# Who adds the first three gated blocks to the residual in the first output projection

**Profile.** The page is one execution under the profiler, slowest core; times in us unless marked ns, Lnnn a source line. Parts: engine busy times, 40 slices in busy tenths (PEclk is TensorE's granted clock), DMA queues, the critical chain, the costliest instruction groups (busy, mean ns, idle before and its releaser), DMA issues.

```text
span 2215.1 us, 26076 instructions
## 1 busy us (share of the span) xinstructions
PE 2127.2 (96%) x9598; PEld 1696.6 (77%) x9598; DVE 1509.8 (68%) x1659; ACT 953.0 (43%) x1232; POOL 165.6 (7%) x227
## 2 busy tenths in 40 slices
PE   6999997789899999999999999999999999999998
PEld 3448885567778788888888888887887878888887
DVE  4769868878777655555555555589878888865554
ACT  3025447533544344334444455434443444444443
POOL 2000021100000000000000008041102000000000
PEclk9999998999999999999999999999999999999999
DMA  9999971579688765567666566565544655557654
GB/s 380 416 366 355 363 264 39 172 273 355 228 278 271 256 190 189 191 194 214 190 187 191 194 206 214 171 180 167 171 146 158 187 174 180 184 182 247 187 190 152
DMA packets 223263, 490.19 MB, mean 221 GB/s; under 512 B 15322, under 2 KB 17728, under 8 KB 221872
## 3 DMA queue, kind: packets, MB, share of 16 engines
q1 hardware_dynamic: 218080, 467.20, 64.0%
q0 software_dynamic: 4112, 17.16, 2.2%
q10 hardware_dynamic: 960, 4.35, 0.5%
HBM read 482.35 MB, written 6.29 MB: 221 GB/s over the span
## 4 chain that ended last, share of the span: by engine, by line
PE 78%; DVE 9%; DMA 8%; ACT 2%; issue 2%; POOL 0%; DVEq 0%; SPq 0%; ACTq 0%; PEldq 0%; POOLq 0%
PE psum L568 72%; DMA ring<-in_w_ada 5%; DVE w_lo L1869 3%; DMA raw<-in_w_gate 2%; DVE acc L1891 1%; ACT w_hi L1245 1%; DMA raw<-in_w_out 1%; PE psum L965 1%; DVE acc_b L1891 1%; PE psum L1005 1%; PE psum L525 1%; PE psum L773 1%; DVE turned L1891 1%; PE psum L1214 0%; PE psum L1017 0%
## 5 line engine op out<-in xcount | busy, mean ns | idle before, releaser
L1869 DVE TENSOR_TENSOR w_lo<-raw,w_hi 128x1024 fp32r<-128x1024 f32 x666 | 819.6, 1237 | 564.9 <-ACT w_hi L1245 554.2
L1245 ACT ACTIVATE w_hi<-raw 128x1024 fp32r<-128x1024 f32 (+1 forms) x666 | 701.2, 1056 | 988.4 <-PE psum L568 844.1
L568 PE MATMUL psum<-w_hi,x_hi 128*128 128x512 f32 (+1 forms) x1920 | 760.5, 396 | 18.1 <-DVE w_lo L1869 17.9
L568 PE MATMUL psum<-w_lo,x_hi 128*128 128x512 f32 (+1 forms) x1920 | 748.3, 390 | 0.0
L568 PE MATMUL psum<-w_hi,x_lo 128*128 128x512 f32 (+1 forms) x1920 | 747.4, 389 | 0.0
L568 PEld LDWEIGHTS psum<-w_hi,x_hi 128*128 128x128 f32 x1920 | 362.1, 189 | 103.2 <-DVE w_lo L1869 18.4
L568 PEld LDWEIGHTS psum<-w_lo,x_hi 128*128 128x128 f32 x1920 | 361.8, 188 | 75.9
L568 PEld LDWEIGHTS psum<-w_hi,x_lo 128*128 128x128 f32 x1920 | 362.5, 189 | 72.7 <-issue 1.0
L568 PE MATMUL psum<-w_hi,f_hi 128*128 128x512 f32 x352 | 137.7, 391 | 0.0
L568 PE MATMUL psum<-w_lo,f_hi 128*128 128x512 f32 x352 | 137.1, 389 | 0.0
L568 PE MATMUL psum<-w_hi,f_lo 128*128 128x512 f32 x352 | 137.0, 389 | 0.0
(11 more groups left out here) (382 smaller groups left out, 1801.8 us busy)
## 6 DMA issues: line engine op xcount, KB each, us to landing
raw<-in_w_in SPq DMA_DIRECT2D x264, 512.0 KB, 4.3
ring<-in_w_ada SPq DMA_DIRECT2D x140, 512.0 KB, 6.3
raw<-in_w_gate SPq DMA_DIRECT2D x88, 512.0 KB, 3.7
raw<-in_w_up SPq DMA_DIRECT2D x88, 512.0 KB, 3.8
raw<-in_w_down SPq DMA_DIRECT2D x88, 512.0 KB, 3.9
raw<-in_w_out SPq DMA_DIRECT2D x64, 512.0 KB, 4.1
raw<-in_w_ada SPq DMA_DIRECT2D x52, 512.0 KB, 4.5
raw<-in_w_branch SPq DMA_DIRECT2D x48, 512.0 KB, 4.2
```

The source lines that it names most:

```text
L568: last = pe.matmul(pair(b)[:, a, 0:width], x[:, k, cut], w[:, s, kk, 0:width], start=(u == 0 and kk == 0 and n == 0), stop=(u == units - 1 ...
L1245: act.activation(w_hi[:, s, :, 0:width], raw[:, r, :, 0:width], ACT.Copy).then_inc(hi_ready, 1)
L1869: dve.tensor_tensor(w_lo[:, s, :, 0:width], raw[:, r, :, 0:width], w_hi[:, s, :, 0:width].bitcast(F32), ALU.subtract).then_inc(raw_used, 1)
```

**Old kernel.**

- median of 3 runs: 2219.17 us (2214.31 to 2219.79)
- the profiled execution: 2216.86 us, of which the span of the trace is 2215.1 us
- PE busy: 2127.2 us, 96% of the span
- DVE busy: 1509.8 us, 68%
- ACT busy: 953.0 us, 43%
- POOL busy: 165.6 us, 7%
- mean granted PE clock: 0.987 of full speed

**Reference program.**

```python
mix = jnp.concatenate([a_out, b_out], axis=-1) @ w_out[l]
x = x + gt1 * mix
h2 = rms_norm(x, g_norm2[l]) * (1 + sc2) + sh2
```

**Patch.** For blocks 0 to 2, DVE only multiplies by the gate, and raises the new semaphore `gated_set`. GpSimd waits for `x1` once, then for `gated_set`, adds `xn` to `x1` for each of the three blocks, and raises `x1_block` after each. Block 3 stays on DVE, which now waits for `x1` and for GpSimd's three blocks ahead of it. Nothing changes on ACT, PE or SP, nor in the order of the letters.

```diff
+        gated_set = sem("gated_set")
...
-            def add_gated(b, beyond, signal=True):
+            def add_gated(b, beyond, signal=True, by_pool=False):
...
                 dve.tensor_tensor(xn[:, :, cut], pair(p), gate, ALU.mult).then_inc(pair_taken[p], 1)
                 pl.step("block")
                 dve.wait_ge(pair_taken[p], (pl.n["block"] + 1 - p) // 2 + 1)
+                if by_pool:
+                    dve.sem_inc(gated_set, 1)
+                    return
                 link(dve.tensor_tensor(x1[:, :, cut], x1[:, :, cut], xn[:, :, cut], ALU.add))
...
                 work(seg[4 if b == 0 else 0:8])
-                if b == 1:
-                    dve.wait_ge(x1_in, 16)
                 if b > 0:
-                    add_gated(b - 1, seg[:8].count("g"))
+                    add_gated(b - 1, seg[:8].count("g"), by_pool=True)
                 work(seg[8:])
                 if b == 2:
                     take_ada(8)
+            dve.wait_ge(x1_in, 16)
+            dve.wait_ge(x1_block, 3)
             add_gated(3, 0)
...
             pool.wait_ge(head_done, 2 + 16)
             pool.dma_start(x1[:, :, :], tok_view(t["x"])).then_inc(x1_in, 16)
+            pool.wait_ge(x1_in, 16)
+            for b in range(3):
+                cut = slice(b * W, (b + 1) * W)
+                pool.wait_ge(gated_set, b + 1)
+                pl.link(pool.tensor_tensor(x1[:, :, cut], x1[:, :, cut], xn[:, :, cut], ALU.add))
+                pool.sem_inc(x1_block, 1)
             inverse_root(8, TT, D)
```

**Outcome.** Run time stayed within half a per cent, up by 0.18%.

| | before | after |
|---|---|---|
| median | 2216.4 us (20 runs, 2212.07 to 2219.79) | 2221.09 us (20 runs, 2217.66 to 2223.66) |
| ratio to before | | 1.0018, 95% interval 1.0013 to 1.0024 |
| profiled execution | 2216.86 us, span 2215.1 | 2221.86 us, span 2220.1 |
| DVE busy | 1509.8 us | 1506.4 us |
| POOL busy | 165.6 us | 174.4 us |

The change makes the kernel slower by 0.18%, about 4 us, as was forecast. The difference is clear of noise, and lies inside the 0.3% that I had called no change. DVE was relieved of 3.4 us of work, and the time got longer.

The account below looks back on a forecast made before the run. DVE and ACT waiting for one another in turn, with PE behind them, was taken as the bound. Three delays (+3.45 us) and one lowered clock (+1.4) gave 2221.7, or 2224.0 on the median; forecast 2223, range 2216 to 2229.

Parts of the forecast that it names:

- What bounds the stretch: At the hand-overs in the projection, DVE and ACT wait for one another in turn, with PE starved behind them 3.11 us.
- Three adds leave DVE and give nothing: DVE sheds three adds of 1.23 us, 3.7 us busy, but waits for ACT's split anyway; gain on the path 0.
- The length of GpSimd's add: GpSimd's add of 128 x 1024 with two inputs, bounded from smaller POOL instructions: 2.3 us.
- The lower bound of 1.9: Shortest GpSimd add considered, 1.92 us, from POOL multiplications with one repeated operand.
- The handing on: From DVE's multiplication to ACT's start: signal 0.1, add 2.3, signal 0.1, so 2.5 us where it was 1.34.
- x: Lengthening of each hand-over by GpSimd's add: 2.5 - 1.34 = 1.15 us.
- Where it lands: Three delays of 1.15 us: PE gap 4.3 at hand-over 1, none at 2, 2.5 at 3; together +3.45 us.
- The clock: PE's new 2.5 us gap at hand-over 3 lowers its clock to 1.2 GHz for a while: +1.4 us, taken once.
- The sum: Profiled execution 2216.86 + 3.45 + 1.4 = 2221.7 us; on the median 2224.0; the middle given, 2223.
- A: Rival at the hand-overs: add takes 1.9 us or part of the delay doesn't arrive; 2219 to 2221 us; chance 0.17.
- B: Rival: GpSimd's add and a two-input DVE instruction run one after the other, x = 2.4; 2226 to 2229 us; chance 0.18.
- C: Rival: DVE goes on with tiles at once and 3.7 us of adds leave the path; 2213 to 2215 us; chance 0.06.

Follow-up runs that it names:

- only block 1: The kernel after, but GpSimd adds block 1 alone and DVE adds blocks 0 and 2; ratio to the kernel before 1.001 (1.0001 to 1.002).
- folds first on DVE: The kernel before (DVE adds), with two folds as ninth and tenth letter of segments 1 to 3; ratio 1.0001 (0.9992 to 1.0011).

**Why the prediction was right.**

*What bounds the stretch.* Right. With ACT's order changed, and nothing else, the gaps at hand-overs 1 and 3 went, and the kernel gained 4 to 5 us.

*Three adds leave DVE and give nothing.* Right: DVE's idle time took all of it (5.29 us for the forecast 5.1), and no DVE instruction ran between the multiplication and ACT's squares.

*The length of GpSimd's add.* 2.3 us was taken from instructions of 128 and 256 elements in the same form; it was 2.38 to 2.40. The lower bound of 1.9, from the form with a repeated operand, was the wrong row. The estimate by the Trainium skill (GPSIMD Engine Reference, Elementwise — side-by-side cycle accounting), 2.25 us from its 4497 ns for 2048 elements, would have been 0.13 short.

*The handing on.* I priced DVE's signal to GpSimd at 0.1 us. It was 508.51 - 508.30 = 0.2. With the longer add, x was 510.98 - 508.30 - 1.34 = 1.34 us, where 1.15 was forecast.

*Where it lands.* Right in kind at all three: longer gap at 1, none at 2, a new one at 3. In size, legs 1 and 2 grew by 1.54 and 1.26 us; about 0.3 of leg 1's is the longer wait for a weight. Leg 3 grew by 3.02, of which 1.3 to 1.4 is the delay and 1.6 to 1.7 the clock. The gap at hand-over 1 came out at 3.92 and not 4.3, since PE ran dry 0.5 us later after the multiplication than before; its other end moved by 7.79 - 6.45 = 1.34 us, measured from the multiplication to the first matmul. The gap at 3 was 2.9 for 2.5, as x counts twice in it.

*The clock.* Forecast at 1.4 us, measured at 1.6 to 1.7. But the rule that I used, that 2.5 us lies among gaps that lowered it, was weaker than it looked: gaps of 2.04 and 1.99 us were followed by full speed, where 2.06 in the earlier trace rows was not, nor were gaps of 2.57 and 2.72 at hand-over 1 (only block 1, and folds first on DVE). Had x been as small as I forecast, this term could as well have been 0.

*The sum.* +3.45 and +1.4 were forecast for the profiled execution, 4.85 us. The stretch itself lost 5.8 us, and the execution 5.0, since a lowered clock late in the second layer was there before and not after. That 4.85 and 5.0 lie so near to each other is luck in part: the stretch cost 1 us more than forecast, and this gave back about 1.3. The medians differ by 4.7 us and the ratio gives 4.0. That I gave 2223 for a measured 2221.09 comes from the start: I had moved the sum of 2221.7 halfway to the 2224.0 that starts from the median of three runs, 2219.17, and with 20 runs the kernel before is at 2216.4, next to its profiled execution.

*The rivals.* A (part of the delay doesn't arrive) falls with the legs. B (the engines meet) is real as a mechanism and didn't occur: the meetings needed an order that the change doesn't have. Its gap of 5.0 us at hand-over 3 was a slip: by its own terms DVE is late there by 7.2 and PE by 2.4 + 0.4, so it is 4.6; the price isn't touched. C (it does what it says) falls twice: not only was DVE's time idle, but where ACT's order lets DVE go on, the add on GpSimd gave nothing that the add on DVE didn't.

**What to carry to other kernels.**

Before moving work off an engine, look at what follows it on that engine: if the next instruction waits for a chain that goes through the moved one, only latency counts, and the slower engine loses. When two engines wait for each other in turn, move the wait: two units more between the product and its squares on ACT were worth 0.24%, and the choice of the adding engine nothing. A slack on PE doesn't swallow a delay of the engine that feeds it, if that engine is busy from there to the next place at which PE is short.

**What the runs showed that I had not expected.**

An instruction that waits for the shared SBUF ports stands in the trace as busy, not as idle: 3.45 us for a DVE tile of 1.23, 3.43 for a fold of 1.28, 3.41 for an add of 2.39. Busy DVE in a stretch with GpSimd beside it can be waiting. Which of the two waits hung on 0.02 to 0.09 us of start.

Gaps of nearly one length differ in their clock: 2.04 and 1.99 us kept full speed here, 2.06, 2.57 and 2.72 did not, and the gap of 2.5 us near 1690 us did in the kernel after and not in the one before. A gap of this length is worth 0 or about 1.5 us, and one can't tell which from its length. The low clock itself lasts unevenly too: about 3 us behind hand-over 1 in the kernel after, over 5 us in the one in which DVE multiplies twice.
